# Causal masking of diagonal attention blocks: a multiplication on Pool replaced by a matmul into the scores

### What is the reference?

```python
def block_attn(args):
    i, qn, qp = args
    s = (jnp.einsum('bqhd,bkhd->bhqk', qn, k_nope)
         + jnp.einsum('bqhr,bkr->bhqk', qp, k_pe)).astype(jnp.float32) * scale
    q_idx = i * BLOCK + jnp.arange(BLOCK)
    mask = key_idx[None, :] <= q_idx[:, None]
    s = jnp.where(mask[None, None], s, -jnp.inf)
    p = jax.nn.softmax(s, axis=-1).astype(v.dtype)
    return jnp.einsum('bhqk,bkhd->bqhd', p, v)
...
y = jnp.concatenate([o_a, o_b], axis=-1) * jax.nn.silu(gate)
x = x + y @ w_out[layer]
return rmsnorm(x, final_norm)
```

### Which lines change?

For a diagonal slot, TensorE adds one matmul to the first block's scores: identity (128 x 128) as weights, a triangle with -30000 below the diagonal and zero elsewhere as the moving data, accumulated into the first 128 columns. Pool's multiplication, its semaphore and the wait of the values product for it are taken out. Pool makes one more constant at the start; some small constants move to other places in SBUF.

```diff
-        TRI = ca.get("tri", [128, 128], BF16)
+        NEGT = ca.get("negt", [128, 128], BF16)
+        IDN = ca.get("idn", [128, 128], BF16)
...
                     m = e.matmul(PSX[k % 2][:, t * 512:t * 512 + 512 - c0], lhsT=KT[hh][:, kb * 128:(kb + 1) * 128], rhs=QR[m_ % 4][:, hh, c0:512],
-                                 start=True, stop=True)
+                                 start=True, stop=not (diag and t == 0))
+                    if diag and t == 0:
+                        m = e.matmul(PSX[k % 2][:, 0:128], lhsT=IDN[:], rhs=NEGT[:], start=False, stop=True)
                 m.then_inc(s_qk, 1)
...
                     q.wait_ge(s_exp, k + 1)
-                    if diag and t == 0:
-                        q.wait_ge(s_msk, masked_before[k] + 1)
                     m = e.matmul(acc[:, c0:512], lhsT=VP[:, kb, hh:hh + 2, :], rhs=PT[k % 3][:, t, 0:512 - c0], start=(s == 0 and n == 0),
...
-            e.tensor_scalar(out=TRI[:], in0=TF[:], scalar1=0.0, scalar2=None, op0=ALU.is_ge).then_inc(s_const, 1)
+            e.tensor_scalar(out=NEGT[:], in0=TF[:], scalar1=0.0, scalar2=NEG, op0=ALU.is_lt, op1=ALU.mult).then_inc(s_const, 1)
+            e.tensor_scalar(out=IDN[:], in0=TF[:], scalar1=0.0, scalar2=None, op0=ALU.is_equal).then_inc(s_const, 1)
...
-            for k in range(NS):
-                if slot_blocks(k)[1]:
-                    q.wait_ge(s_exp, k + 1)
-                    e.tensor_tensor(out=PT[k % 3][:, 0, 0:128], in0=PT[k % 3][:, 0, 0:128], in1=TRI[:], op=ALU.mult).then_inc(s_msk, 1)
```

More of the change, by code:

```diff
@@ L267, in build @@
         SINKS, RBA, RBB = CPACK[:, 24:32], CPACK[:, 32:40], CPACK[:, 40:48]
[L268 to L273, removed]
+        GQS = CPACK[:, 20:22]
+        ESK = SINKS
+        SMALL = ca.get("small", [128, 3], F32)
+        EPSC, PIH, ONEC = SMALL[:, 0:1], SMALL[:, 1:2], SMALL[:, 2:3]
         ONES = ca.get("ones", [128, 128], BF16)
-        TRI = ca.get("tri", [128, 128], BF16)
+        NEGT = ca.get("negt", [128, 128], BF16)
+        IDN = ca.get("idn", [128, 128], BF16)
         WKV = ca.get("wkv", [128, 1024], BF16)
@@ L351, in build @@
         YA = pb.get("ya", [128, 512], F32)
+        SS4 = pb.get("ss4", [128, 2, 3, 2], F32)
         PT = [SB("pt%d" % i, [128, 2, 512], BF16, pt_off + 2048 * i) for i in range(3)]
@@ L405, in build @@
         s_exp = sem("probs_made")
-        s_msk = sem("probs_masked")
         s_pv = sem("pv_done")
@@ L460, in slot_blocks @@
             return [(8 * j + g, 128 * g), (8 * j + 4 + g, 128 * g)], True
-        masked_before = [0]
-        for k in range(NS):
-            masked_before.append(masked_before[-1] + (1 if slot_blocks(k)[1] else 0))
         fill = {k: [] for k in range(-1, NS + 1)}
@@ L895, in act_prog @@
                 square(0, b)
-            e.activation(out=ESK[:], in_=SINKS, func=AF.Exp).then_inc(s_esk, 1)
-            e.activation(out=GQS[:], in_=GQ, func=AF.Copy, scale=SCALE).then_inc(s_gqs, 1)
+            e.activation(out=ESK, in_=SINKS, func=AF.Exp).then_inc(s_esk, 1)
+            e.activation(out=GQS, in_=GQ, func=AF.Copy, scale=SCALE).then_inc(s_gqs, 1)
             for en in plan:
@@ L1265, in pool_prog @@
             q = Eng(e)
-            e.memset(EPSC[:], EPS)
-            e.memset(PIH[:], math.pi / 2)
-            e.memset(ONEC[:], 1.0)
+            e.memset(EPSC, EPS)
+            e.memset(PIH, math.pi / 2)
+            e.memset(ONEC, 1.0)
             e.memset(ONES[:], 1.0).then_inc(s_const, 1)
@@ L1300, in pool_prog @@
             q.wait_ge(s_const, 11)
-            e.tensor_scalar(out=TRI[:], in0=TF[:], scalar1=0.0, scalar2=None, op0=ALU.is_ge).then_inc(s_const, 1)
+            e.tensor_scalar(out=NEGT[:], in0=TF[:], scalar1=0.0, scalar2=NEG, op0=ALU.is_lt, op1=ALU.mult).then_inc(s_const, 1)
+            e.tensor_scalar(out=IDN[:], in0=TF[:], scalar1=0.0, scalar2=None, op0=ALU.is_equal).then_inc(s_const, 1)
             e.tensor_scalar(out=TM[0][:], in0=TF[:], scalar1=0.0, scalar2=None, op0=ALU.is_lt).then_inc(s_const, 1)
             e.tensor_scalar(out=TM[1][:], in0=TF[:], scalar1=0.0, scalar2=None, op0=ALU.is_ge).then_inc(s_const, 1)
-            q.wait_ge(s_const, 14)
+            q.wait_ge(s_const, 15)
             q.wait_ge(s_ind, 2)
```

### Where does the old version spend its time?

One profiled execution on the slowest core, in us unless ns is written; L12 is line 12 of the kernel. 1 busy time (PEld: TensorE's weight loads), 2 busy tenths in 40 slices (PEclk: granted clock), 3 DMA queues, 4 the chain that ended last, 5 costly groups with the idle time before them and its releaser, 6 DMA issues.

```text
span 1827.7 us, 28618 instructions; the slowest of 8 cores (1818.7 to 1827.7 us)
## 1 busy us (share of the span) xinstructions
PE 1608.2 (88%) x8389; PEld 701.0 (38%) x8544; DVE 944.3 (52%) x1243; ACT 1439.0 (79%) x1796; POOL 350.6 (19%) x450
## 2 busy tenths in 40 slices
PE   2689988888888599999889999989999989999995
PEld 0264333333333234443334444334443344444442
DVE  4536687787775653222454322263322296555546
ACT  3338767767756499999789999879999978889983
POOL 2013344443447410000021000011100011100000
PEclk9779999999999799999999999999999999999997
DMA  9630332232220621211012111121111202433223
GB/s 215 176 115 11 137 120 82 90 131 77 89 73 25 155 82 53 64 53 64 24 64 70 53 64 53 36 64 64 58 64 47 64 13 81 140 109 116 93 104 138
DMA packets 40036, 152.11 MB, mean 83 GB/s; under 512 B 5200, under 2 KB 5840, under 8 KB 36432
## 3 DMA queue, kind: packets, MB, share of 16 engines
q1 hardware_dynamic: 38880, 142.80, 23.4%
q0 software_dynamic: 1008, 7.47, 2.5%
HBM read 104.77 MB, written 52.95 MB: 86 GB/s over the span
## 4 chain that ended last, share of the span: by engine, by line
PE 65%; DVE 11%; ACT 8%; issue 7%; DMA 6%; POOL 2%; SPq 1%; DVEq 0%; another core or an unknown queue 0%; ACTq 0%; POOLq 0%
PE psx L842 22%; PE psx L865 21%; PE psx L708 9%; ACT pt L991 7%; PE psx L825 5%; DMA xt<-xt 2%; DMA tab_spill<-sin 1%; DVE rc L1232 1%; PE psx L723 1%; PE psx L733 1%; PE psx L753 1%; DMA tabo<-tab_spill 1%; DMA g_spill<-sg 1%; PE psx L764 1%; PE psx L790 1%
## 5 line engine op out<-in xcount | busy, mean ns | idle before, releaser
L991 ACT ACTIVATE pt<-psx 128x1024 bf16<-128x1024 f32 (+3 forms) x1152 | 1052.1, 951 | 123.0 <-PE psx L842 92.7
L842 PE MATMUL psx<-qr,kt 128*128 128x512 bf16 (+3 forms) x2261 | 638.6, 362 | 44.0 <-ACT pt L991 26.6
L865 PE MATMUL psx<-pt,vp 128*128 128x512 bf16 (+3 forms) x2253 | 646.5, 362 | 16.6 <-POOL pt L1347 11.9
L865 PEld LDWEIGHTS psx<-pt,vp 128*128 128x128 bf16 x2304 | 224.7, 98 | 283.2 <-issue 47.2
L842 PEld LDWEIGHTS psx<-qr,kt 128*128 128x128 bf16 x2304 | 191.4, 97 | 335.1 <-issue 240.0
L1347 POOL TENSOR_TENSOR pt<-pt,tri 128x128 bf16<-128x128 bf16 x256 | 116.9, 460 | 1056.5 <-ACT pt L991 1050.3
L1186 DVE TENSOR_TENSOR rr<-psx,xo 128x512 f32<-128x512 f32 x128 | 88.0, 690 | 282.0 <-PE psx L825 280.4
L1327 POOL TENSOR_TENSOR ps<-px,eb 128x512 bf16<-128x512 f32 x128 | 170.9, 1353 | 209.4 <-ACT px L960 202.1
L825 PE MATMUL psx<-wo,g 128*128 128x512 bf16 x501 | 188.3, 385 | 10.7 <-DVE g L1212 5.1
L708 PE MATMUL psx<-ho,w3g 128*128 128x512 bf16 x492 | 121.8, 388 | 7.1 <-DVE t L1066 3.0
L1174 DVE CAST vp<-psx 128x512 bf16<-128x512 f32 x62 | 42.8, 691 | 150.5 <-PE psx L814 150.0
(11 more groups left out here) (121 smaller groups left out, 1433.7 us busy)
## 6 DMA issues: line engine op xcount, KB each, us to landing
xt<-xt SPq DMA_DIRECT2D x15, 2048.0 KB, 10.0
xo<-x_own SPq DMA_DIRECT2D x32, 512.0 KB, 4.6
r_spill<-rr SPq DMA_DIRECT2D x32, 512.0 KB, 2.9
xo<-r_spill SPq DMA_DIRECT2D x32, 512.0 KB, 3.6
out<-ob SPq DMA_DIRECT2D x32, 512.0 KB, 2.7
q_spill<-qst SPq DMA_DIRECT2D x32, 256.0 KB, 2.7
g_spill<-sg SPq DMA_DIRECT2D x8, 1024.0 KB, 3.9
qr<-q_spill SPq DMA_DIRECT2D x32, 256.0 KB, 3.5
```

Source lines behind the costliest of these rows:

```text
L842: m = e.matmul(PSX[k % 2][:, t * 512:t * 512 + 512 - c0], lhsT=KT[hh][:, kb * 128:(kb + 1) * 128], rhs=QR[m_ % 4][:, hh, c0:512], start=Tr ...
L865: m = e.matmul(acc[:, c0:512], lhsT=VP[:, kb, hh:hh + 2, :], rhs=PT[k % 3][:, t, 0:512 - c0], start=(s == 0 and n == 0), stop=(s == 4 * j ...
L991: e.activation(out=PT[k % 3][:, :, 0:w], in_=PSX[k % 2][:].rearrange("p (a b) -> p a b", a=2)[:, :, 0:w], func=AF.Exp).then_inc(s_exp, 1)
```

### What were the times without the change?

| | |
|---|---|
| time, median of 3 runs | 1829.4 us (1829.37 to 1830.61) |
| profiled execution, its own time | 1829.22 us |
| span of the slowest core in the profile | 1827.7 us (cores 1818.7 to 1827.7) |
| TensorE matmul busy | 1608.2 us (88%) |
| ScalarE busy | 1439.0 us (79%) |
| VectorE busy | 944.3 us (52%) |
| Pool busy | 350.6 us (19%) |
| mean granted TensorE clock, this core | 0.965 |

### What happened to the run time?

The kernel now needs 0.72% less time.

The kernel after took 1816.4 us (1816.3 to 1817.6), beside 1829.5 us of the kernel before, timed with it: a ratio of 0.9928, 95% interval 0.9911 to 0.9945, or 13.2 us less. The prediction said 1825 us, between 1808 and 1842. The profiled execution's spans run from 1809.7 to 1816.0 us, on core 7 the longest; its TensorE clock was 0.969 on the mean.

What follows compares the result with a forecast made beforehand. The prediction took TensorE as the tighter engine of the attention stage, ScalarE close behind. It summed 1829.4 - 20 for mask waits + 16 for new products to about 1825 us, between 1808 and 1842, with chance 0.45 of faster.

Steps and rivals of the forecast that it cites:

- Removing the masks: Attention stage: without Pool's 256 multiplications, 119 waits of values products' weight loads at 0.17 us go, worth about 20 us.
- The new matmuls: On TensorE before the exponential: 256 products of 128 columns, 0.073 us each, 19 us in all, 15 to 16 after hiding.
- the two nearly cancel: After diagonal slots ScalarE idled 0.80 us for the next scores, which start earlier by mask waits, later by new products.
- The other side: Attention stage: only 11.9 us of waits real, 19 us of products paid, some 4 us later exponentials: about 1840 us; slower 0.35.

### Why was the prediction right, and which of its terms were wrong?

The main cause of the 13.2 us: TensorE no longer waits for Pool in two kinds of places that the prediction did not know. The kernel before with Pool's load of the output weights merely issued behind the first eight masks took 1822.5 us instead of 1829.1; with three of VectorE's norm steps also moved off the diagonal slots, and still every mask on Pool and no matmul added, 1818.4 us. So 10.7 of the 13.2 us are had by order alone, some 2 us of them because TensorE's clock then fell in fewer places. Placed in the traces (medians of eight cores; a unit is one chunk of queries of one head, a pass the 16 units of one pair of heads), the stage is 12.4 us shorter: 5.7 us in the first unit, where a blocked queue is gone; 3.5 us in the last pass, where a collision of Pool with VectorE is gone; some 3.3 us from the exchange of mask against matmul in all the rest (the other masks cost some 11.5 us, the new matmuls some 8); 0.8 us because TensorE's clock does not fall in pass 2; and the end takes 0.9 us back.

That the time came out faster and inside the range is in part luck: the gain was three times the forecast 4.4 us, and 9 us of it stood in places that the prediction had not seen.

1. *"Removing the masks is worth about 20 us, 0.17 us for each of 119 waits."* The sum was right by luck, and its make-up wrong. The kernel without any mask took 1807.7 us, 21.4 less than before. But 5.7 us of that stood in the first unit of 64, where Pool's queue held the masks behind a load that waited 6.02 us for a store; some 3.5 us went with the masks stretched beside VectorE in the last pass (at equal clock it took 308.9 us before, 305.4 with the norm steps moved); and the other mask waits come to some 11.5 us, little more than half of what was counted (0.8 us more is the clock). The step that failed was to take the waits as alike, at the 0.17 us of one sampled unit. Of the 119 one was 6.2 us long, and of the 15 put down to Pool one was 5.50 us; the column with the longest wait of each kind shows it:

```profile
POOL pt L1347 <- ACT pt L991: 1050.3, 166, 39.4
...
PEld psx L865 <- issue: 47.2, 119, 6.2
...
PE psx L865 <- POOL pt L1347: 11.9, 15, 5.5
```

(Waits of the stage before: us in total, times, longest us.) Nor did a mean of 460 ns tell that the masks were 428 ns in the median and up to 1407 ns in the last pass.

2. *"The new matmuls cost 0.073 us each, 15 to 16 us after what hides."* Mis-sized by half: with the matmuls the stage is some 8 us longer than without, 0.03 us each. A price read where the products stand back to back on TensorE, 0.05 us here, holds only where TensorE is the engine waited for. Part of it fell into time in which the scores came late anyway. The list of waits hardly shows it (scores for ScalarE: 25.8 us in the trace after, 26.7 without any mask), because a product of 512 columns is recorded with 0.379 us while the next one starts 0.216 us after it, so that the record covers a shorter wait. The starts show it: over the 47 units between the first unit and the last pass the matmuls add 10.2 us of columns, the scores start 68.0 us late in all with them and 72.0 without (beyond the columns of the product ahead), and the time is 6.0 us longer. So 4 of the 10.2 us were hidden. That the scores waited there for the exponential is how the queue is ordered; a start alone does not name what it waited for.

3. *"In a diagonal unit the two nearly cancel, and the sum leans faster."* Right for the units that it was read from. Over the 47 units between the first one and the last pass, the kernel after gained 2.4 us, 0.8 us of them by the clock, so 0.03 us a unit. Both terms had been priced too high (20 us for some 11.5, 16 us for some 8), and there the two errors cancelled. The forecast of 1825 us was that wash, and the 1816 us came mostly from units that the sample did not show.

4. *"The other side: only 11.9 us of waits are real, and all 19 us of matmuls are paid."* This fell on both counts. The weight loads' 47.2 us without a releaser vanished with the mask (2.8 us after), so they were mask waits; and the matmuls cost 8 us.

On the collision: the Trainium skill, page "SBUF — State Buffer", section "Who interferes with whom", says that a VectorE instruction with two SBUF inputs contends with a Pool instruction that reads SBUF, and that the contention is an exclusive lock. The traces agree: the mask took up to 1407 ns beside a norm step of 1.3 us with two SBUF inputs, and ended some 0.28 us after the step's end; in the same units with that step moved away it took 428 ns at most. Which of the two engines' ports it is, no run here shows.

### What carries over to other kernels?

Before pricing the removal of a small step by its mean and its total wait, look at the longest wait and the slowest instance, and where they stand: here 9 of 13.2 us came from a handful of 256 masks. When Pool holds a step of the critical chain, look for loads with long waits ahead of it in its queue, and for VectorE operations with two SBUF inputs beside it; here both were mended by order alone. A masking matmul that accumulates into the scores cost 0.03 us each here, somewhat less than a mask on Pool cost outside the two bad places (11.5 us for 256, 0.045 us each), so the exchange by itself is worth little; it paid by taking an engine out of the chain.

### What did the runs show that was not expected?

A fall of TensorE's clock costs 1.6 us in pass 4, and the kernel after has it on seven of eight cores. In the pass's second chunk TensorE waits for VectorE (2.42 us on core 0, 2.22 us on core 3). Core 0 of the kernel after, in stretches of 4 us (length, then busy us and instructions of PE, PEld, DVE, ACT and POOL, then the granted clock as a share, the DMA share, GB/s):

```profile
1500.00:1504.00 4.00, 2.61 (x11) 1.25 (x12) 2.60 (x3) 1.65 (x2) 0.00 (x0) 0.83 0.00 0
1504.00:1508.00 4.00, 4.00 (x18) 1.64 (x15) 0.69 (x1) 2.36 (x3) 0.00 (x0) 0.75 0.00 0
1508.00:1512.00 4.00, 3.87 (x26) 2.06 (x25) 0.95 (x2) 3.19 (x6) 0.00 (x0) 1.00 0.02 4
```

Core 3 of the same execution, at the same work:

```profile
1500.00:1504.00 4.00, 2.31 (x12) 1.11 (x13) 2.71 (x4) 1.77 (x3) 0.00 (x0) 1.00 0.00 0
1504.00:1508.00 4.00, 4.00 (x26) 2.07 (x25) 0.79 (x2) 3.89 (x5) 0.00 (x0) 1.00 0.00 0
```

On core 0 the share fell to 0.83 and 0.75, a mix of the two levels of 1.2 and 2.4 GHz; on core 3 it stayed at the upper level, and 26 products were done where core 0 did 18. Pass 4 took 302.1 us on core 3 and 303.7 us on the others. With the load later and the norm steps moved, one core of eight showed the fall (0.74 there) and took 305.6 us against 304.0 for the median; with the norm steps moved alone seven show it (0.67 in the stretch from 1512 us on the slowest core), with the load later alone none, without any mask all eight, and before five, which took 308.9 to 309.0 us where two others took 307.6.

The kernel before has a second such place in pass 2, on six of eight cores: they took 293.0 to 293.2 us, the other two 292.2. Core 1, which has the fall, and core 2, which hasn't, at the same work:

```profile
914.00:918.00 4.00, 3.15 (x11) 1.42 (x12) 2.19 (x4) 1.32 (x2) 0.27 (x1) 0.61 0.61 200
```

```profile
922.00:926.00 4.00, 3.42 (x18) 1.60 (x18) 3.45 (x5) 2.95 (x4) 0.00 (x0) 1.00 0.76 269
```

The kernel after has no fall in that pass. What tips it was not tried. A kernel that is a little earlier or later at such a place can thus gain or lose 0.8 to 1.6 us that have nothing to do with its edit.
